# Sample attention: the cached window rows loaded as runs of neighbouring rows, 8 KB to a partition

## The chip, the core and the metric

The kernel runs on one core of a Trainium2 chip, as one launch. The metric is the device time of that launch in microseconds (us): the median of several runs. The engines named below are PE (TensorE, matrix multiply; PEld its weight loads), ACT (ScalarE), DVE (VectorE), POOL (GpSimd) and SP (SyncE, which here only issues transfers). "Lnnn" is a line of the kernel before.

## The reference, cut to what matters

One layer of a decoder with three attention branches, for a prompt of 2048 tokens and for eight decoding samples of eight new tokens each. The part touched here is the dilated window attention of the samples. For each sample there is a cache of 2048 past key rows and value rows of 256 floats (4 heads x 64, 1 KB to a row), to which the eight new rows are appended:

```
k_cat = concatenate([cache_win_k, kb], axis=1)          # (8, 2056, 4, 64)
for w, r in ((128, 1), (512, 4), (2048, 16)):
    idx = 2048 + arange(8)[:, None] - r * arange(w // r + 1)[None, :]
    kg, vg = k_cat[:, idx], v_cat[:, idx]               # 129 keys for each new token
    s = einsum('bthd,btkhd->bhtk', q, kg) * 64 ** -0.5
    p, lse = masked_softmax_stats(s, idx >= 0)
    o = einsum('bhtk,btkhd->bthd', p, vg)
out = sum over the three patterns of softmax(lse) * o
```

The three patterns together are one softmax over the union of the rows, in which a row counts as many times as patterns name it. Of rows 0 to 1535 only the pattern with stride 16 reads any: for token t the rows 16q + t, so over the eight tokens the first eight rows of every sixteen. Rows 1536 to 2047 are all read. That makes 768 + 512 = 1280 cached rows a sample.

## The kernel before, in words

The launch runs in three stages: input projection and prompt attention (to about 1075 us of the profile), sample attention (about 1075 to 1500 us), and the output projection. The change is in the second stage, `sample_attention`.

**The main loop.** Sample attention is written as 32 steps (NPAIR), four to a sample; a step handles 2048 past positions of the latent attention (two "page loads" l = 2n and 2n + 1, each 1 MB of latent rows). In step n PE scores the step's keys (L2217, `dec_scores`), multiplies the probabilities of step n - 1 with their values (L2255, `dec_outs`) and turns the new probabilities (L2242, `dec_p_turned`). ACT takes the exponentials (L2425) and copies the turned probabilities out (L2418, `dec_pT`). DVE turns the keys of step n + 1 (L2497, L2499), takes the maximum of the scores (`maxima`, L2505) and accumulates (L2530, L2531). POOL issues the indirect page loads (L2141, L2146), each of the latter once PE has finished with the buffer. Order on each engine is the order of the text; semaphores tie them.

**The riders.** The window attention of one sample rides on some steps (RIDES = {3: 0, 6: 1, 9: 2, 13: 3, 16: 4, 19: 5, 23: 6, 26: 7}). In step 3, for example, PE turns the key rows of sample 0 (`turn_rows`, L2271) directly after the probabilities, then does that step's values, then scores the window (`score_rows`, L2297); in step 4 it turns the window probabilities and multiplies them with the value rows (`value_rows`, L2319 to L2327). `turn_rows` waits for win_k_loaded (K_LOADS), `value_rows` for win_v_loaded (V_LOADS). ACT and DVE copy the turned key rows out (L2412, L2522).

**Where the rows lie.** `k_rows` and `v_rows` hold ten tiles of 128 rows: partition p of tile m is one row of 1 KB. Tiles 0 to 5 hold the 768 sparse rows: partition 16t + k of tile g is row 256g + 16k + t. Tiles 6 to 9 hold rows 1536 to 2047, 128 neighbouring rows to a tile. The loads are issued by SP in `load_rows`: for each array and sample, eight transfers of 96 KB for the sparse rows (one for each t, to 16 partitions, L2059) and one of 512 KB for the rest (L2061). `load_window(s)` issues the loads of K, `mem_kT`, then of V, `v_new` and `mem_v`; for sample 0 it waits for PE to have finished three page loads (pv_done), for the others until the former sample's rows are used.

**Counts and mask.** `win_mult` (a table of the host, 32 rows of 1288 columns, the last 8 for the new rows, in the order of the tiles) says how often each row counts for each token. It is laid into `ways`, which for the time is the memory of `winT`, and `win_mask` (0 or -1e30) into `ways_mask`: six transfers (L2082 to L2085) after three fills by POOL (L2150, L2151, L2156). In step 1 DVE, after building the window queries (L2542), raises `ways` to at least 1 (L2547); ACT takes the logarithm (L2466); in step 2 DVE adds the scaled logarithm to the mask (`window_mask`, L2551). From then on `ways_mask` is added to the window scores (L2513).

Names used below: WIN_TILES = 8 (the tiles handled by both halves of PE's rows), REST_TILES = 2, HALF = 4, Q = 64, W = 32.

## Time and profile before

| | |
|---|---|
| median of 3 runs | 1857.37 us (1856.45 to 1861.85) |
| span of the profiled execution | 1910.3 us |
| own time of the profiled execution | no other figure than its span is given |
| PE busy | 1800.9 us, 94% of the span |
| DVE, ACT, POOL busy | 1079.4, 810.4, 414.3 us |
| mean TensorE clock granted | 0.983 of full speed |
| data moved | 281.58 MB in 296108 packets |

The page and the views come from one profiled execution on core 0. Times in them are microseconds from the start of the span. A row of the timeline gives start, duration, engine, line, operation, output and inputs, how many instructions it merges, and in brackets how long the engine was idle before and on whom it waited. A matmul's end is modelled; that of an ACT or DVE instruction is recorded. SPq and POOLq rows are the issuing of transfers.

### The profile page before, as it was taken

The numbers are of one execution on the slowest core, as the hardware profiler recorded it, in microseconds if no ns is written. First come the engines' busy times: TensorE is split into PE (matmuls) and PEld (weight loads), VectorE is DVE, ScalarE is ACT, GpSimd is POOL, SyncE is SP. The second block draws the span as 40 slices with busy tenths as digits, with TensorE's granted clock in tenths as the row PEclk, the third lists the DMA queues.
The fourth block names the chain that finished last, engine by engine and source line by source line (L and its number), as shares of the span: only waits on it lengthen the run. The fifth ranks groups of instructions, "written<-read, shape, count | busy, mean of one in ns | idle before, by whom it ended". The sixth has DMA issues, their size and how long they took to land. (4 is left out here: it accounts for less than half of the span.)

```text
span 1910.3 us, 46581 instructions
## 1 busy us (share of the span) xinstructions
PE 1800.9 (94%) x18256; PEld 1373.5 (72%) x18256; DVE 1079.4 (57%) x2808; ACT 810.4 (42%) x1778; POOL 414.3 (22%) x567
## 2 busy tenths in 40 slices
PE   7999999998999899999999689989999889999998
PEld 6988988766787666767676455555555678888886
DVE  5443433787745676667776466656656844333342
ACT  5332322887823455565655132222222533333332
POOL 0101101265012221133012322222222311211110
PEclk9999999999999999999999799999999999999999
DMA  8746554733476420112002588978976574444442
GB/s 301 178 100 139 117 116 105 239 115 117 132 196 183 150 60 18 45 54 58 19 26 95 193 239 243 251 245 243 257 224 218 159 198 132 133 126 128 147 132 66
DMA packets 296108, 281.58 MB, mean 147 GB/s; under 512 B 139976, under 2 KB 256536, under 8 KB 287000
## 3 DMA queue, kind: packets, MB, share of 16 engines
q1 hardware_dynamic: 277576, 186.60, 38.2%
q0 software_dynamic: 18352, 92.44, 13.1%
q8 instruction: 130, 2.13, 0.5%
q14 instruction: 50, 0.41, 0.1%
HBM read 215.09 MB, written 55.48 MB: 142 GB/s over the span
## 5 line engine op out<-in xcount | busy, mean ns | idle before, releaser
L104 PE MATMUL proj_acc<-proj_w_hi,proj_x_hi 128*128 128x512 f32 (+2 forms) x512 | 182.0, 355 | 10.8 <-DVE proj_x_lo L362 8.3
L105 PE MATMUL proj_acc<-proj_w_lo,proj_x_hi 128*128 128x512 f32 (+2 forms) x512 | 181.6, 355 | 0.0
L106 PE MATMUL proj_acc<-proj_w_hi,proj_x_lo 128*128 128x512 f32 (+2 forms) x512 | 181.4, 354 | 0.0
L1857 DVE CUSTOM_DVE_ANT_0 mla_probs<-mla_scores,keep_in_rms 128x512 f32<-128x512 f32 x192 | 124.8, 687 | 59.2 <-PE mla_scores L1731 58.9
L1807 ACT ACTIVATE mla_probs<-mla_probs,mla_bias 128x256 f32<-128x256 f32 (+15 forms) x128 | 152.9, 1196 | 8.2 <-DVE mla_bias L1861 7.0
L1731 PE MATMUL mla_scores<-prompt_kr_parts,mla_q_parts 64*128 64x512 f32 (+3 forms) x640 | 134.2, 366 | 0.0
L104 PEld LDWEIGHTS proj_acc<-proj_w_hi,proj_x_hi 128*128 128x128 f32 x512 | 97.1, 190 | 22.2 <-issue 8.3
L2425 ACT ACTIVATE dec_probs<-dec_scores,sample_nb 128x1024 f32<-128x1024 f32 x32 | 35.6, 1113 | 173.7 <-DVE sample_nb L2506 148.5
L105 PEld LDWEIGHTS proj_acc<-proj_w_lo,proj_x_hi 128*128 128x128 f32 x512 | 97.2, 190 | 10.6
L106 PEld LDWEIGHTS proj_acc<-proj_w_hi,proj_x_lo 128*128 128x128 f32 x512 | 97.0, 189 | 10.4
L884 ACT ACTIVATE win_probs<-win_probs,win_rec 128x256 f32<-128x256 f32 (+1 forms) x192 | 86.6, 453 | 20.3 <-DVE win_rec L920 19.8
L1756 PEld LDWEIGHTS mla_turned<-host_ident,mla_probs 64*128 64x128 f32 x2180 | 80.0, 140 | 15.1 <-ACT mla_probs L1807 8.3
L2217 PE MATMUL dec_scores<-dec_keysT,sample_q_lat 32*64 32x256 f32 x2048 | 78.4, 394 | 12.4 <-issue 12.0
L1731 PE MATMUL mla_scores<-mla_even_k_hi,mla_q_parts 64*128 64x512 f32 (+3 forms) x320 | 79.4, 405 | 9.6 <-DVE mla_lowest L1857 7.7
L1756 PE MATMUL mla_turned<-host_ident,mla_probs 64*128 64x64 f32 x2180 | 84.4, 224 | 3.6 <-ACT mla_probs L1807 3.6
L104 PE MATMUL fin_gate<-fin_wg_hi,fin_x_hi 128*128 128x512 f32 x224 | 87.2, 389 | 0.0
L106 PE MATMUL fin_gate<-fin_wg_hi,fin_x_lo 128*128 128x512 f32 x224 | 87.2, 389 | 0.0
L105 PE MATMUL fin_gate<-fin_wg_lo,fin_x_hi 128*128 128x512 f32 x224 | 87.1, 389 | 0.0
L1857 DVE CUSTOM_DVE_ANT_0 mla_probs<-mla_scores,mla_mask 128x256 f32<-128x256 f32 (+3 forms) x128 | 57.7, 488 | 46.7 <-PE mla_scores L1731 46.1
L2217 PE MATMUL dec_scores<-late_turned,sample_q_lat 32*64 32x256 f32 x1920 | 75.5, 389 | 8.8 <-issue 8.1
L1670 POOL CAST mla_q_parts<-host_buf 128x256 fp32r<-128x256 f32 x31 | 12.3, 397 | 312.9 <-DMA host_buf<-mla_qr 163.1
L1819 ACT ACTIVATE prompt_q_nope<-mla_turned 128x512 f32<-128x512 f32 x72 | 42.5, 593 | 87.4 <-PE mla_turned L1756 85.5
(467 smaller groups left out, 4505.7 us busy)
## 6 DMA issues: line engine op xcount, KB each, us to landing
featT<-proj_blocks SPq DMA_DIRECT2D x68, 180.0 KB, 4.9
win_v_tile<-wv_out SPq DMA_DIRECT2D x75, 128.0 KB
memory_x_raw<-in_xT SPq DMA_DIRECT2D x17, 512.0 KB, 5.5
proj_rows<-in_x SPq DMA_DIRECT2D x17, 512.0 KB, 3.7
late_ckv<-in_xT SPq DMA_DIRECT2D x17, 512.0 KB, 6.6
late_ckv<-in_x SPq DMA_DIRECT2D x17, 512.0 KB, 3.7
y_out<-host_buf POOLq DMA_DIRECT2D x16, 512.0 KB, 6.4
late_ckv<-late_ckv SPq DMA_DIRECT2D x248, 32.0 KB, 1.8
```

What stands on the lines that cost most here:

```text
L104: pe.matmul(out, lh, rh, start=start, stop=False)
L105: pe.matmul(out, lh, rl, start=False, stop=False)
L106: return pe.matmul(out, ll, rh, start=False, stop=stop)
L884: act.activation(pr, pr, ACT.Exp, bias=low[:, h:h + 1], scale=-1.0, accum_out=total[:, h:h + 1]).then_inc(exp_done, 1)
L1670: pool.tensor_copy(qn_hi[:, v, :], qn_raw[:, u % 2, :]).then_inc(q_high, 1)
L1731: mm = pe.matmul(scores[:, at % 3, 0:n], lhs[rows, :], rhs[rows, :], start=a == 0, stop=a == len(parts) - 1)
L1756: mm = pe.transpose(turned[:, r % 2, lane, (kb * 2 * QB + w) * 64:(kb * 2 * QB + w + 1) * 64], probs[rows, u % 2, w, src * P:(src + 1) * P ...
L1807: act.activation(row, row, ACT.Exp, bias=bias[:, at:at + 1], scale=-1.0, accum_out=total[:, at:at + 1]).then_inc(exp_done, 1)
L1819: act.activation(dst, src, ACT.Copy).then_inc(turned_act, 1)
L1857: dve.tensor_tensor_reduce(probs[:, u % 2, w, c * CH:c * CH + wide], scores[:, n % 3, 0:wide], add, -MLA_SCALE, -LOWEST, ALU.add, ALU.min, ...
L2217: mm = pe.matmul(out, lhs, rhs, start=k == 0, stop=k == CB)
L2425: act.activation(probs[:].rearrange("p j (r k) -> p r j k", r=4), scores[:, :, 0:2 * P].rearrange("p r (j k) -> p r j k", k=UNIT), ACT.Exp ...
```

## The change

The rows lie otherwise in `k_rows` and `v_rows`. Partitions 0 to 95 now hold in tiles 0 to 7 the eight neighbouring rows 16q to 16q + 7, partitions 96 to 127 the eight rows from 1536 + 8(q - 96), and tiles 8 and 9 hold the last 256 rows, two to a partition. Each array is loaded with three transfers: 96 pieces of 8 KB, 32 pieces of 8 KB, 128 pieces of 2 KB. The rows are the same 1280 and so are the bytes.

Since the host's table keeps its order, DVE brings the counts into the new order: they are loaded to the memory of `pT_win` and `restT` (three transfers in place of six; `win_mask` is no longer loaded), six copies write `ways`, and the mask is made from the counts by two tensor_scalar instructions. Three fills by POOL become fills of other sizes. ACT's logarithm waits for ways_link 8 in place of 1.

```
-    SPARSE, WIN_TILES, REST_TILES = 6, 8, 2
+    WIN_TILES, REST_TILES = 8, 2
+    SPARSE, STRIDE, EACH = 96, 16, 16
+    DENSE_AT = SPARSE * STRIDE
+    REST_AT = DENSE_AT + (P - SPARSE) * WIN_TILES
...
+    counts, rest_counts = pT_win[:].rearrange("p k j q -> p (k j q)"), restT[:].rearrange("p c n -> p (c n)")[:, 0:REST]
...
-    K_LOADS, V_LOADS = (DEC_T + 2) * 16, (DEC_T + 3) * 16
+    K_LOADS, V_LOADS = (3 + 1) * 16, (3 + 2) * 16
...
         def load_rows(dst, name, s, loaded):
-            sparse = io[name][s, 0:SPARSE * 256, :].rearrange("(g k s) c -> s k g c", k=16, s=16)
-            for t in range(DEC_T):
-                sp.dma_start(dst[16 * t:16 * t + 16, 0:SPARSE, :], sparse[t]).then_inc(loaded, 16)
-            dense = io[name][s, SPARSE * 256:, :].rearrange("(g p) c -> p g c", p=P)
-            sp.dma_start(dst[:, SPARSE:, :], dense).then_inc(loaded, 16)
+            sparse = io[name][s, 0:DENSE_AT, :].rearrange("(q t) c -> q t c", t=STRIDE)
+            sp.dma_start(dst[0:SPARSE, 0:WIN_TILES, :], sparse[:, 0:WIN_TILES, :]).then_inc(loaded, 16)
+            dense = io[name][s, DENSE_AT:REST_AT, :].rearrange("(q t) c -> q t c", t=WIN_TILES)
+            sp.dma_start(dst[SPARSE:, 0:WIN_TILES, :], dense).then_inc(loaded, 16)
+            rest = io[name][s, REST_AT:, :].rearrange("(q t) c -> q t c", t=REST_TILES)
+            sp.dma_start(dst[:, WIN_TILES:, :], rest).then_inc(loaded, 16)
...
-        for dst, name in ((ways, "win_mult"), (ways_mask, "win_mask")):
-            sp.dma_start(dst[0:W, 0:512], io[name][:, 0:512]).then_inc(ways_loaded, 16)
-            sp.dma_start(dst[Q:Q + W, 0:512], io[name][:, 512:1024]).then_inc(ways_loaded, 16)
-            sp.dma_start(dst[0:W, 512:], io[name][:, 1024:]).then_inc(ways_loaded, 16)
+        for half in (0, Q):
+            sp.dma_start(counts[half:half + W, :], io["win_mult"][:, 0:MULT_REST]).then_inc(ways_loaded, 16)
+        sp.dma_start(rest_counts[0:W, :], io["win_mult"][:, MULT_REST:]).then_inc(ways_loaded, 16)
...
-        pool.memset(ways, 1.0).then_inc(ways_set, 1)
-        pool.memset(ways_mask[:], 0.0).then_inc(ways_set, 1)
+        pool.memset(counts, 1.0).then_inc(ways_set, 1)
+        pool.memset(rest_counts, 1.0).then_inc(ways_set, 1)
...
-                act.wait_ge(ways_link, 1)
+                act.wait_ge(ways_link, WAYS_MOVED + 2)
...
-            dve.wait_ge(ways_loaded, 96)
+            dve.wait_ge(ways_loaded, 48)
+            for half in range(2):
+                rows, tiles = slice(half * Q, (half + 1) * Q), slice(half * HALF, (half + 1) * HALF)
+                by_tile = ways[rows, 0:HALF * P].rearrange("p (m q) -> p m q", q=P)
+                sparse = counts[rows, 0:MULT_DENSE].rearrange("p (g t k) -> p t g k", g=GROUPS, k=EACH)[:, tiles, :, :]
+                dve.tensor_copy(by_tile[:, :, 0:SPARSE].rearrange("p m (g k) -> p m g k", k=EACH), sparse).then_inc(ways_link, 1)
+                dense = counts[rows, MULT_DENSE:].rearrange("p (q t) -> p t q", t=WIN_TILES)[:, tiles, :]
+                dve.tensor_copy(by_tile[:, :, SPARSE:], dense).then_inc(ways_link, 1)
+            rest = rest_counts[:, 0:REST_TILES * P].rearrange("p (q t) -> p t q", t=REST_TILES)
+            dve.tensor_copy(ways[:, HALF * P:WAYS - DEC_T].rearrange("p (m q) -> p m q", q=P), rest).then_inc(ways_link, 1)
+            link(dve.tensor_copy(ways[:, WAYS - DEC_T:], rest_counts[:, REST - DEC_T:]), ways_link, WAYS_MOVED)
+            link(dve.tensor_scalar(ways_mask[:], ways, 1.0, -NEG, ALU.min, ALU.mult), ways_link, WAYS_MOVED + 1)
             dve.tensor_scalar(ways, ways, 1.0, None, ALU.max).then_inc(ways_link, 1)
...
         def window_mask():
             dve.wait_ge(ways_log, 1)
-            dve.scalar_tensor_tensor(ways_mask[:], ways, 1.0 / ATT_SCALE, ways_mask[:], ALU.mult, ALU.add).then_inc(ways_link, 1)
-            dve.wait_ge(ways_link, 2)
+            link(dve.tensor_scalar(ways_mask[:], ways_mask[:], NEG, None, ALU.add), ways_link, WAYS_MOVED + 3)
+            link(dve.scalar_tensor_tensor(ways_mask[:], ways, 1.0 / ATT_SCALE, ways_mask[:], ALU.mult, ALU.add), ways_link, WAYS_MOVED + 4)
```

`link` lets an instruction raise a semaphore and makes DVE wait for it before its next instruction. Here MULT_DENSE = 768, MULT_REST = 1024, GROUPS = 6 and WAYS_MOVED = 6.

## Rows read from the trace of the kernel before

**Rows 1.** Waits, 1110 to 1480 us: engine, line, releaser; us in total, times, longest.
```profile
PE dec_scores L2271 <- DMA dec_mem_kT<-in_mem_kT: 4.0, 1, 4.0
PE dec_outs L2327 <- DMA dec_mem_v<-in_mem_v: 2.5, 1, 2.5
```
**Rows 2.** Timeline of PE, steps 2 to 4.
```profile
1112.52 3.51 PE L2217 MATMUL dec_scores<-dec_keysT,sample_q_lat 32*64 32x256 f32 x64
1116.98 1.98 PE L2217 MATMUL dec_scores<-dec_keysT,sample_q_lat 32*64 32x256 f32 x64
1122.27 0.71 PE L2242 MATMUL dec_p_turned<-host_ident,dec_probs 64*128 64x64 f32 x16
...
1127.01 1.97 PE L2271 MATMUL dec_scores<-host_ident,dec_k_rows 64*128 64x64 f32 x32 [4.04 <-DMA dec_mem_kT<-in_mem_kT]
...
1145.81 1.95 PE L2327 MATMUL dec_outs<-dec_v_rows,dec_pT_win 128*64 128x256 f32 x16 [2.55 <-DMA dec_mem_v<-in_mem_v]
```
**Rows 3.** Timeline of ACT, steps 2 to 8.
```profile
1110.62 1.11 ACT L2425 ACTIVATE dec_probs<-dec_scores,sample_nb 128x1024 f32<-128x1024 f32 x1 [3.22 <-DVE sample_nb L2506]
...
1121.01 1.11 ACT L2425 ACTIVATE dec_probs<-dec_scores,sample_nb 128x1024 f32<-128x1024 f32 x1 [7.31 <-issue]
...
1126.48 1.02 ACT L2418 ACTIVATE dec_pT<-dec_p_turned 128x1024 f32<-128x1024 f32 x1 [4.09 <-remote]
...
1145.14 1.11 ACT L2425 ACTIVATE dec_probs<-dec_scores,sample_nb 128x1024 f32<-128x1024 f32 x1 [2.30 <-DVE sample_nb L2506]
...
1156.72 1.11 ACT L2425 ACTIVATE dec_probs<-dec_scores,sample_nb 128x1024 f32<-128x1024 f32 x1 [5.82 <-DVE sample_nb L2506]
...
1168.64 1.11 ACT L2425 ACTIVATE dec_probs<-dec_scores,sample_nb 128x1024 f32<-128x1024 f32 x1 [5.43 <-DVE sample_nb L2506]
...
1189.13 1.11 ACT L2425 ACTIVATE dec_probs<-dec_scores,sample_nb 128x1024 f32<-128x1024 f32 x1 [2.30 <-DVE sample_nb L2506]
...
1198.09 1.11 ACT L2425 ACTIVATE dec_probs<-dec_scores,sample_nb 128x1024 f32<-128x1024 f32 x1 [5.82 <-DVE sample_nb L2506]
```
**Rows 4.** Timeline of POOL, the last page issue of steps 2, 3 and 6.
```profile
1113.30 0.95 POOL L2141 DMA_INDIRECT dec_kr<-in_cache_kr,sample_rows_of  x1 [0.30 <-issue]
...
1124.45 0.95 POOL L2141 DMA_INDIRECT dec_kr<-in_cache_kr,sample_rows_of  x1 [0.30 <-issue]
...
1172.08 0.95 POOL L2141 DMA_INDIRECT dec_kr<-in_cache_kr,sample_rows_of  x1 [0.30 <-issue]
```
**Rows 5.** Timeline of PE, the values of step 6.
```profile
1174.04 3.25 PE L2255 MATMUL dec_outs<-late_ckv,dec_pT 128*64 128x256 f32 x27 [0.58 <-issue]
```
**Rows 6.** Timeline of SP, first loads of sample 0's key rows.
```profile
1110.07 3.63 SPq L2059 DMA_DIRECT2D dec_k_rows<-in_win_k  x8
```
**Rows 7.** DMA view, 1184 to 1200 us: rate in 40 slices of 0.4 us; a queue's share.
```profile
GB/s 82 31 108 202 243 200 90 154 31 18 64 202 192 241 136 143 131 118 125 292 356 351 343 353 295 149 128 118 141 128 154 143 151 146 146 143 136 133 156 253
...
q1 hardware_dynamic: 2818, 2.59, 89.1%
```
**Rows 8.** Timeline of DVE, steps 1 to 3.
```profile
1103.15 0.56 DVE L2547 TENSOR_SCALAR dec_winT<-dec_winT 128x776 f32<-128x776 f32 x1
...
1109.11 1.23 DVE L2505 TENSOR_REDUCE dec_gmax<-dec_scores 128x1 f32<-128x1024 f32 x1 [0.21 <-PE dec_scores L2217]
...
1119.50 1.22 DVE L2505 TENSOR_REDUCE dec_gmax<-dec_scores 128x1 f32<-128x1024 f32 x1 [0.90 <-PE dec_scores L2217]
```
**Rows 9.** Single lines of DVE: duration ns min/median/max, first and last start, form.
```profile
L2522 DVE COPY dec_winT<-dec_scores x16: 680/691/692, 1128.2 to 1449.6; 128x512 f32<-128x512 f32 x16
L2522 DVE COPY dec_restT<-dec_scores x16: 278/282/286, 1133.9 to 1453.4; 128x128 f32<-128x128 f32 x16
...
L2535 DVE COPY dec_acc_win<-dec_outs x8: 424/425/426, 1147.8 to 1464.7; 128x256 f32<-128x256 f32 x8
```
**Rows 10.** Windows of steps 11 and 12: us, engines' busy, PEclk, DMA share, GB/s.
```profile
1239.20:1250.90 11.70, 10.37 (x196) 6.21 (x194) 7.24 (x10) 2.44 (x5) 3.84 (x5) 1.00 0.93 289
1250.90:1264.00 13.10, 11.79 (x196) 6.55 (x192) 7.23 (x10) 2.37 (x4) 3.78 (x5) 0.87 0.49 184
```

More of the change, by code:

```diff
@@ L1958, in sample_attention @@
     AHEAD = 8
-    SPARSE, WIN_TILES, REST_TILES = 6, 8, 2
+    WIN_TILES, REST_TILES = 8, 2
+    SPARSE, STRIDE, EACH = 96, 16, 16
+    DENSE_AT = SPARSE * STRIDE
+    REST_AT = DENSE_AT + (P - SPARSE) * WIN_TILES
     REST = REST_TILES * P + DEC_T
     WAYS = WIN_TILES * P // 2 + REST
+    GROUPS = SPARSE // EACH
+    MULT_DENSE, MULT_REST = GROUPS * P, WIN_TILES * P
     MEM = slice(Q + W, Q + 2 * W)
@@ L2048, in sample_attention @@
     loads_of = lambda l: 32 * (l // AHEAD + (1 if l % AHEAD >= EARLY else 0))
-    PAST_LINKS, WIN_LINKS = 9, 13
-    K_LOADS, V_LOADS = (DEC_T + 2) * 16, (DEC_T + 3) * 16
+    PAST_LINKS, WIN_LINKS, WAYS_MOVED = 9, 13, 6
+    K_LOADS, V_LOADS = (3 + 1) * 16, (3 + 2) * 16
     rider_before = lambda n: RIDES.get(n - 1)
@@ L2155, in gpsimd @@
         pool.wait_ge(q_zero, 1)
-        pool.memset(ways_mask[Q:, WAYS - DEC_T:], NEG).then_inc(ways_set, 1)
+        pool.memset(rest_counts[Q:, REST - DEC_T:], 0.0).then_inc(ways_set, 1)
         for l in range(AHEAD + 2, NP):
```

## The prediction

> **What bounds the kernel now.** I read the shares of busy time first: PE is busy for 94% of the span, so what counts is where PE stands still. Next the chain of waits over the whole span; within sample attention it runs through PE's matmuls almost throughout, with one foreign piece, the landing of sample 0's value rows. Then the waits of the stretch in which window rows are loaded. They name a DMA as PE's releaser only twice, both times for sample 0: 4.0 us for the key rows and 2.5 us for the value rows [rows 1]. For samples 1 to 7 no wait of PE, DVE or ACT ends with these loads. So eight samples' loads get quicker, but only sample 0's are waited for. The reader is to see in [rows 2] where the two gaps stand: behind the turned probabilities of step 3, and ahead of the window values of step 4.
>
> A wait that is read off an idle time can be too large or too small, so I price both by the period of the main loop, start of one exponential to the start of the next [rows 3]. Step 3 to 4 takes 1145.14 - 1121.01 = 24.13 us; the same pair of steps for sample 1 (6 to 7), where the rows are there in time, takes 1189.13 - 1168.64 = 20.49. Step 4 to 5 takes 11.58, its twin 7 to 8 takes 8.96. So the first gap is worth 3.6 us and the second 2.6, together **6.2 us**.
>
> Why 3.6 and not the 4.04 of the gap: in step 3 ACT's copy of the turned probabilities starts only at 1126.48, though PE's records of the turning end at 1122.98. The same hold shows without any wait for rows: in step 6 PE's values resume at 1174.04 [rows 5]. Both times it ends about 1.05 us after POOL's last page issue (1124.45 + 0.95 = 1125.40, then 1126.48; 1172.08 + 0.95 = 1173.03, then 1174.04) [rows 3 to 5]. So in step 3 PE would have been held until 1126.5 anyway, and the rows came 0.5 us later. What early rows give is that their turning (1.97 us) is issued within the hold rather than behind it; step 6 shows just that.
>
> **Part 1, the transfers.** SP issues 3 transfers in place of 9 for each of 16 arrays. Eight sparse ones take 3.63 us to issue [rows 6], 0.45 each; 6 fewer save 2.7 us an array on SP. SP's time lies beside all else except for sample 0, where K, then V, are issued while PE runs towards them.
>
> The bytes are the same; the rate is not. In 1184 to 1200 us only window rows move. The 14 slices from 1194.0 on, in which the eight sparse transfers of V run, show 118 to 156 GB/s, and 14 x 0.4 us x 0.14 = 0.78 MB are just their bytes. The five slices from 1192.0, with the 512 KB transfer to 128 partitions, also in pieces of 1 KB, show 295 to 356 GB/s [rows 7]. The queue is busy meanwhile (89.1%), so it is the kind of transfer that is slow, not a lack of it. Whether few partitions or the 16 KB distance of the rows in DRAM makes the sparse ones slow, these rows can't part: both differ. The new transfer goes to 96 partitions in pieces of 8 KB but keeps the 16 KB distance. I take 350 GB/s. K with its memory keys is 1536 KB, 4.5 us; a page load issued in that time (about 1.1 MB) shares the rings, 3.3 us; with 2 us for issue and first bytes K is in by about 1120, against PE's need at 1122.3. V needs 4.5 us more, 1124.5, against 1143.3. Both gaps go: **-6.2 us**. Bounds: 0 (rates stay) and -6.6 (both idle times in full, 4.04 + 2.55).
>
> Here the Trainium skill has a rule that bears on which of the two it is. Its page "SBUF — State Buffer", section "Door 1: The DMA port swizzle", says in short that a DMA's bandwidth hangs on how many of SBUF's 16 ports the partitions written reach, four neighbouring partitions to a port, with another 32 partitions on the same one. By it 16 partitions reach four ports and 0 to 95 all sixteen; the slow slices would be the ports' doing and the new transfer free of it. By DRAM distance it would stay slow. The trace's two rates agree with the rule, but don't prove it.
>
> What becomes late next: with K in time, the hold by POOL's issues; with V in time, nothing: PE ends its scores of step 4 at 1143.3, and the exponentials it needs next are done by 1146.3.
>
> **Part 2, counts and mask on DVE.** Step 1 gets six copies and a tensor_scalar. From [rows 9] a copy costs 282 ns for 128 elements a partition, 425 for 256, 691 for 512, so 1.04 ns an element; these read PSUM, the new ones SBUF with strides. Two of 384 elements at 0.56, two of 128 at 0.28, one of 256 at 0.43, one of 8 at 0.15: 2.26 us. The tensor_scalar of 128x776 is 0.56 [rows 8]. Instructions of DVE overlap by some 0.08 us; less six overlaps and with three short waits of `link` it is **2.4 us**. Bounds: 1.7 if the copies run at the rate of the tensor_scalar (0.73 ns an element), 5.0 if strides double them. Nearest are the copies.
>
> Queued behind it on DVE are the keys of step 3 and the maximum of step 2, which had 0.21 us of idle ahead [rows 8]; PE's turned probabilities of step 2 wait for it by way of ACT, and they had started directly after the values. So PE gets late by 2.2 us there. Part of it is given back: in step 2 PE's 64 matmuls took 3.51 us where the next 64 took 1.98 [rows 2], since POOL's last issue of that step ends at 1114.25 [rows 4] and holds PE as above; PE's new wait, to about 1114.2, lies over this hold. That returns up to 1.5 us. In step 2 `window_mask` gets one more tensor_scalar, 0.6 us with its wait. DVE's own chain is then 2.2 + 0.6 = 2.8 late, less the 0.90 idle ahead of step 3's maximum [rows 8]: 1.9 us. PE's own lateness is 0.7 to 2.2. I take **+2.0 us** that reach step 3; bounds +0.7 and +4.7.
>
> On ACT the logarithm starts 3 us later; ahead of the exponentials of step 2 ACT had 3.22 us of idle [rows 3] and these move by 2.2 too, so it costs nothing, and if the cover were gone it would be about the same 2 us again, not more. POOL's fills are 1024 and 264 columns in place of two of 776: less, and PE is not behind them. Three transfers of counts go on SP (1.4 us less of issue), whose landing DVE awaited without idle.
>
> The Trainium skill, in the same section of the same page, speaks against this part: it says that accesses which leave a 16-byte line of SBUF at each element pay a penalty. Of the 1288 elements copied the 256 dense ones are read 32 bytes apart; doubling these would be an estimate of 0.3 us more, 2.3 in place of 2.0. No row here shows such a read.
>
> **Sum.** -3.6 - 2.6 + 2.0 = **-4.2 us** in the profiled execution, of 1910.3. The timed runs are 2.8% shorter than the profiled span; that does not change 4 us visibly. 1857.4 - 4.2 = **1853.2 us**.
>
> **The rivals.**
>
> *Rates stay (16 KB distance).* K and V land as before, at 1127 and 1145.7. For it: the distance is kept. Against: the sparse pieces get 8 times longer. Part 2's lateness then vanishes in the waits for rows. Time: -0, 1857.4.
>
> *K's gap gives little.* PE is held to 1126.5 in any case, later still with part 2, and should the turning not slip under the hold, K gives only 0.5 us. For it: hold and idle are not told apart by the records of step 3. Against: steps 6 and 3 differ by 3.6. Time: -0.5 - 2.6 + 2.0 = -1.1, 1856.3.
>
> *The clock gives more.* Rings freed of slow packets let PE's small gaps shrink, and the stretches at half clock go. Step 12 takes 13.1 us with a clock of 0.87 where step 11 takes 11.7 at 1.00 [rows 10]; in the granted clock there are four such stretches between 1150 and 1480. Price 4 x 1.4 = 5.6 more, -9.8: 1847.6. For it: one more stretch, at 1127.0, follows PE's wait for K directly. Against: the four stand behind no wait for rows.
>
> *The clock takes more (slower).* The same mechanism the other way: PE now idles some 2 us ahead of step 2's turning, and denser bursts of transfers fall beside each rider; if each of the eight samples brings one stretch at half clock that was not there, 8 x 1.4 - 4.2 = +7.0: 1864.4. It decides from three stretches on. For it: the clock fell right after the 4.04 us idle. Against: the idles of the riders 1 to 7 are not touched.
>
> **How the numbers follow.** About 0.3%, 5.6 us, is what a measurement of this kernel can tell from no change. Forecast (-4.2, its own spread -1.5 to -7) 0.48; rates stay 0.12; K gives little 0.13; clock gives more 0.17; slower 0.10. Faster by over 0.3%: 0.16 of the fourth case and 0.14 of the forecast's upper end, 0.30. Slower by over 0.3%: 0.09. Within: 0.61. Range: from the clock case, 1847.5, to 1860.5, which takes in the rates that stay and DVE's upper bound (-1.1 + 2.7 and something over), and leaves out most of the slower case.
>
> **What would show it.** Right: no wait of PE for `mem_kT` or `mem_v`; step 3 to 4 about 20.5 us and 4 to 5 about 9.0; the maximum of step 2 about 2.2 us later than now, that of step 3 about 2; sparse rates near 350 GB/s; packets under 2 KB fewer by 20480. Wrong: a rate still near 140 GB/s; copies of 1 us and more, so that step 2 to 3 is stretched by over 4 us; steps of the riders 1 to 7 that change in length at all, since I let none of them move; more or fewer stretches at half clock.

## The result, and the profile after

The changed kernel takes 1869.4 us (median of 7 runs, 1865.0 to 1874.1) against 1856.7 us of the kernel before on the same chip: ratio 1.0071, interval 1.0052 to 1.0089. It is 12.7 us **slower**. The forecast was 1853.2 us, and the range ended at 1860.5.

One thing has to be said before any row is compared. The execution whose profile the prediction read spans 1910.3 us, where the timed runs take 1857. The kernel before was profiled again in the first experiment (`before_again`). That execution spans 1856.8 us, as the timed runs do. From here on "before" means that execution; the rows of [rows 1 to 10] stand beside it only where they mislead.

The waits of PE in 1115 to 1450 us, which holds steps 3 to 26, before:

```profile
PE dec_scores L2217 <- issue: 6.2, 5, 2.7
PE dec_p_turned L2242 <- ACT dec_probs L2425: 1.3, 1, 1.3
PE dec_outs L2255 <- issue: 0.6, 1, 0.6
```

and after:

```profile
PE dec_scores L2223 <- issue: 9.0, 11, 1.8
PE dec_outs L2261 <- issue: 5.5, 3, 2.4
PE dec_p_turned L2248 <- issue: 1.7, 1, 1.7
PE dec_p_turned L2248 <- ACT dec_probs L2431: 0.2, 1, 0.2
```

The columns are the releaser, the total in us, the times and the longest. Neither has a row with `mem_kT` or `mem_v`, the two waits of [rows 1]. What grew is "issue", idle time of PE that no semaphore explains.

I took the main loop apart by the period of [rows 3], start of one exponential to the start of the next. The starts that bound the parts, before:

```profile
1116.73 1.11 ACT L2425 ACTIVATE dec_probs<-dec_scores,sample_nb 128x1024 f32<-128x1024 f32 x1 [7.47 <-DVE sample_nb L2506]
...
1134.58 1.11 ACT L2425 ACTIVATE dec_probs<-dec_scores,sample_nb 128x1024 f32<-128x1024 f32 x1 [2.82 <-DVE sample_nb L2506]
...
1394.86 1.11 ACT L2425 ACTIVATE dec_probs<-dec_scores,sample_nb 128x1024 f32<-128x1024 f32 x1 [8.53 <-DVE sample_nb L2506]
```

and after:

```profile
1117.24 1.11 ACT L2431 ACTIVATE dec_probs<-dec_scores,sample_nb 128x1024 f32<-128x1024 f32 x1 [7.93 <-DVE sample_nb L2512]
...
1134.74 1.11 ACT L2431 ACTIVATE dec_probs<-dec_scores,sample_nb 128x1024 f32<-128x1024 f32 x1 [2.48 <-DVE sample_nb L2512]
...
1408.41 1.11 ACT L2431 ACTIVATE dec_probs<-dec_scores,sample_nb 128x1024 f32<-128x1024 f32 x1 [7.12 <-DVE sample_nb L2512]
```

These are the starts of steps 3, 4 and 26. Steps 0 to 3 take 41.9 us before and 44.7 after, steps 3 to 26 take 278.1 and 291.2, steps 26 to 31 take 58.1 both times. So 13.0 of the 15.8 us stand in steps 3 to 26, in which the rows of samples 1 to 7 are loaded and which the prediction had left alone. Step 3 to 4, from which it wanted 3.6 us, takes 17.85 before and 17.50 after. Step 4 to 5, from which it wanted 2.6, takes 14.75 before and 10.95 after, but not by a wait for rows: before, PE stands there for 2.7 us marked "issue" (1140.49 to 1143.20), and from 1142.4 on the clock is at half for 6.8 us; its twin, step 7 to 8, takes 9.1.

The windows of steps 3 to 26 (us, PE busy, its weight loads, DVE, ACT and POOL busy, clock, DMA share, GB/s), before:

```profile
1116.73:1394.86 278.13, 268.65 (x5113) 170.87 (x5111) 194.09 (x314) 83.77 (x162) 87.42 (x93) 0.99 0.97 287
```

and after:

```profile
1117.24:1408.41 291.17, 272.71 (x5113) 171.97 (x5111) 194.17 (x314) 83.80 (x163) 87.70 (x93) 0.99 0.88 270
```

PE idles 9.5 us before and 18.5 after, and is 4.1 us longer over the same 5113 matmuls. DVE, ACT and POOL do the same work in the same time. The DMA engines are less busy and move fewer GB/s, so their mean load doesn't explain the loss. Most of the 4.1 us isn't slower matmuls: the end of a matmul is modelled, and part of a stop counts as busy. Taken from start to start, matmul by matmul, the 13.0 us stand with 10.1 at the stops over 0.5 us of either kernel, 0.5 in the stretches at half clock and 2.4 in smaller pieces between.

### The profile page after: what moved, and what is told of

The parts are those of the page before. It is cut to its first block and busy times, and to the rows that moved or that the text cites. A ratio compares the mean times of both kernels' runs of the same rounds, so it can differ in the third digit from the quotient of the medians.

```text
span 1872.4 us, 46490 instructions
## 1 busy us (share of the span) xinstructions
PE 1776.3 (95%) x18256; PEld 1361.3 (73%) x18256; DVE 1082.3 (58%) x2816; ACT 809.2 (43%) x1778; POOL 415.6 (22%) x567
## 2 busy tenths in 40 slices
DMA packets 278043, 281.53 MB, mean 150 GB/s; under 512 B 138392, under 2 KB 234440, under 8 KB 266888
## 3 DMA queue, kind: packets, MB, share of 16 engines
q8 instruction: 130, 2.13, 0.5%
## 5 line engine op out<-in xcount | busy, mean ns | idle before, releaser
L1756 PEld LDWEIGHTS mla_turned<-host_ident,mla_probs 64*128 64x128 f32 x2180 | 80.3, 140 | 14.4 <-ACT mla_probs L1807 7.3
L2223 PE MATMUL dec_scores<-dec_keysT,sample_q_lat 32*64 32x256 f32 x2048 | 71.9, 405 | 6.2 <-DVE dec_krT L2505 3.3
```

Source lines behind the costliest of these rows:

```text
L1756: mm = pe.transpose(turned[:, r % 2, lane, (kb * 2 * QB + w) * 64:(kb * 2 * QB + w + 1) * 64], probs[rows, u % 2, w, src * P:(src + 1) * P ...
L2223: mm = pe.matmul(out, lhs, rhs, start=k == 0, stop=k == CB)
```

## What a gap looks like

Three of the twelve gaps over 0.5 us in steps 3 to 26 of the changed kernel, in the timeline of PE:

```profile
1187.89 1.89 PE L2261 MATMUL dec_outs<-dec_more,dec_pT 128*64 128x256 f32 x14 [2.04 <-issue]
...
1270.11 0.69 PE L2223 MATMUL dec_scores<-dec_krT,sample_q_rot 32*64 32x256 f32 x15 [1.83 <-issue]
...
1391.84 0.81 PE L2261 MATMUL dec_outs<-dec_more,dec_pT 128*64 128x256 f32 x5 [2.35 <-issue]
```

Each stands in the middle of a row of like matmuls whose operands were there for the ones before. The DMA view of a narrow window ahead of the third, 1388.8 to 1389.0 us, has a visitor:

```profile
q1 hardware_dynamic: 13, 0.04, 85.1%
q8 instruction: 1, 0.02, 48.1%
```

The queue named "instruction" moves one piece of 16 KB there; in the records of the trace it starts at 1388.9 and takes 1.54 us. PE stands from 1389.48 and resumes at 1391.84, 1.4 us after it has ended. For the other two it is 1185.0 + 1.31 and 1267.5 + 1.26, with 1.5 and 1.4 us to the resumption. Before, after and in the eight experiments in which SP doesn't wait for its loads there are 45 gaps over 0.5 us in steps 3 to 26, and each ends 1.27 to 1.71 us after such a transfer has ended.

The second thing is stronger. Count PE's matmuls from the first of the stage's exponentials on. Gaps over 0.5 us stand ahead of these numbers (gap in us behind each):

```
before          961 2.7            2732 0.9  3363 0.6                              5639 2.1
after           961 1.1  1088 1.7  1593 0.6  1720 2.0  2732 0.9  3237 1.8  4122 1.1
                4499 0.6 4626 1.7  5259 0.6  5384 2.4  5639 0.7
rows_only       1720 2.3 2478 1.9  4122 1.1  4499 0.6  4626 2.0  5384 2.1  5639 0.9
counts_only     961 1.6  1088 1.7  1216 1.7  2732 0.9  3237 3.9                    5639 2.1
pieces_4k       2478 0.8 2732 0.7                                                  5639 0.8
pieces_2k                                                                          5639 0.6
pieces_1k       1216 0.7 2732 0.9  4122 0.5  5259 0.6                              5639 1.4
no_rows_...     4373 1.0                                                           5639 0.5
keys_8k_...     961 0.5  1593 1.2  5384 1.5                                        5639 0.7
change_with_2k                                                                     5639 0.9
```

Different kernels stop at the same matmuls, and these lie 125 to 128 apart or a multiple of some 126.5: places of the program, not of time. With a weight load to each matmul that is 253 of PE's instructions and the few waits between them. So PE runs through a block of its program, and the next block isn't there yet. The page "Runtime: NRT & Kernel Launch" of the Trainium skill, section "Instruction fetch mechanics", says that an engine's program streams in blocks of 16 KB, 256 instructions, over a DMA queue of its own; the trace agrees (130 pieces, 2.13 MB, some 40 of them while PE does the 5113 matmuls of steps 3 to 26, and the spacing). The same section says that the cost is mostly hidden. Here it is in `no_rows_after_first` (2 gaps, 1.6 us), and not in the changed kernel.

The trace shows the lateness itself too. Take the 40 pieces of this queue that start between matmuls 552 and 5387 in `no_rows_after_first`, the kernel without the loads of samples 1 to 7, and ask of each how long after PE has passed the same matmul it starts in another kernel. The piece ahead of the stop at 961 starts there at matmul 855; with 2 KB pieces at 863, after at 947, before at 961. More than 2 us late are 16 of the 40 after (the latest by 5.9 us), 15 in `rows_only` (7.8), 7 before (5.7), and none with 2 KB (1.8). The last column of the table behind the experiments has them all.

Some of the stretches of low clock begin at the gaps: of two windows of 5 us in the changed kernel, the one with the end of the gap at 1391.84 in it runs at a mean granted clock of 0.75, that is partly at 1.2 GHz in place of 2.4 (columns: us, busy us of PE, its weight loads, DVE, ACT, POOL, clock, DMA share, GB/s).

```profile
1385.00:1390.00 5.00, 4.49 (x93) 2.56 (x90) 4.00 (x6) 2.07 (x4) 0.00 (x0) 1.00 1.07 205
1390.00:1395.00 5.00, 3.17 (x53) 1.98 (x60) 2.00 (x3) 0.00 (x0) 0.00 (x0) 0.75 1.01 194
```

## The experiments

**The kernel before, again.** No edit.

> The unchanged kernel before, for a trace whose span fits its timed runs: the span that the prediction was read from is 1910.3 us, its timed runs are 1849.8 to 1862.7. If that profiled execution was a stretched one, the new span is 1850 to 1862 us, and the copies of turned probabilities behind POOL's issues start 0.75 us after the turning in nearly all of the 32 steps, as they do in the kernel after, not 1.3 to 4.2 us as in half of the steps of the first trace. Step 3 to 4 and step 4 to 5 then show what the waits for sample 0's rows are worth in a normal execution: the first trace says 3.6 and 2.6 us; if they are artefacts of it, step 3 to 4 takes 17.3 to 17.5 us and 4 to 5 about 9 to 11, as in the kernel after. Step 1 to 2: about 10.6 us by the first trace, about 16 if the late own_head transfer (5.3 us of DVE's idle in the kernel after) is there too.

Measured: 1857.7 us, ratio 1.0011 (0.9996 to 1.0026), span 1856.8. No wait for `mem_kT` or `mem_v`, and no hold: ACT's copy of the turned probabilities starts 0.04 us after the last matmul of the turning in every step, where in the first profile it came up to 3.5 us later. PE's timeline in step 3:

```profile
1117.98 0.72 PE L2242 MATMUL dec_p_turned<-host_ident,dec_probs 64*128 64x64 f32 x16
1118.54 1.18 PE L2271 MATMUL dec_scores<-host_ident,dec_k_rows 64*128 64x64 f32 x32
1119.82 3.67 PE L2255 MATMUL dec_outs<-dec_more,dec_pT 128*64 128x256 f32 x32
```

The key rows of sample 0 are turned directly behind the probabilities, where [rows 2] has 4.04 us of waiting. Their loads start earlier against the need. SP:

```profile
1101.85 3.63 SPq L2059 DMA_DIRECT2D dec_k_rows<-in_win_k  x8
```

That is 16.7 us ahead of the turning at 1118.54; in the first profile it was 12.9 (1110.07 [rows 6] to 1122.98). Step 1 to 2, in which they are issued, took 10.7 us there and takes 17.1 here. Both gaps that the prediction wanted to win, and the hold behind POOL's issues, belonged to that first execution. Step 4 to 5, expected at 9 to 11 us, takes 14.75, for the stop and the clock named above.

**Transfers without DVE's part, and DVE's part without the transfers.** `rows_only` has the three transfers and the new places of the rows, but the table comes from the host in the new order and the mask is loaded as before. `counts_only` keeps the nine transfers and has DVE's copies and the mask made from the counts.

```
rows_only:
-    rows = [16 * (16 * g + p % 16) + p // 16 for g in range(6) for p in range(P)] + list(range(1536, WIN + DEC_T))
+    rows = [16 * q + m if q < 96 else 1536 + 8 * (q - 96) + m for m in range(8) for q in range(P)]
+    rows += [1792 + 2 * q + m for m in range(2) for q in range(P)] + list(range(WIN, WIN + DEC_T))
counts_only, load_rows:
+            sparse = io[name][s, 0:6 * 256, :].rearrange("(g k s) c -> s k g c", k=16, s=16)
+            for t in range(DEC_T):
+                sp.dma_start(dst[16 * t:16 * t + 16, 0:6, :], sparse[t]).then_inc(loaded, 16)
...
```

> The transfers of the change alone: rows laid out and loaded as in the kernel after, but the host's table of counts is written in the new order, so that counts and mask are loaded as before and DVE's six copies and two tensor_scalar instructions are not there. Theory DVE (the rearrangement of counts ahead of step 2's maximum costs the 12.7 us): faster than before by what the rows' wait is worth, 1850 to 1857 us. Theory pieces (8 KB pieces of the window rows hold up other transfers, PE's instructions above all, in each rider): slower than before by most of the 12.7 us, 1863 to 1869, with gaps of PE of 1 to 2.4 us in the steps behind the riders. If both share, 1857 to 1863.

> The other half of the change alone: row layout and row transfers as before; counts loaded to the spare buffers, copied by six DVE copies of the same sizes (without a reordering, since the layout is the old one) and the mask made by two tensor_scalar instructions. Theory DVE: 1866 to 1872 us. Theory pieces: 2 to 5 us over before, 1859 to 1862, step 1 to 2 longer by some 3 us and step 2 to 3 by at most 1.

Measured: `rows_only` 1867.95 us, ratio **1.0069** (1.0046 to 1.0091); `counts_only` 1858.9 us, 1.0013 (0.9993 to 1.0033). The transfers alone give the whole loss. DVE's part costs nothing that can be told; step 1 to 2, which was expected some 3 us longer with it, takes 16.9 us against 17.1. The window of steps 3 to 26 in `rows_only` and two of its gaps:

```profile
1118.82:1406.07 287.25, 273.21 (x5113) 172.83 (x5111) 194.07 (x314) 83.77 (x162) 87.41 (x93) 0.98 0.89 274
```

```profile
1185.59 3.43 PE L2259 MATMUL dec_outs<-dec_more,dec_pT 128*64 128x256 f32 x14 [2.32 <-issue]
1228.94 0.68 PE L2221 MATMUL dec_scores<-late_turned,sample_q_lat 32*64 32x256 f32 x11 [1.87 <-issue]
```

The first is the "x14" of the changed kernel at 1187.89: the same matmul, another kernel. Stretches at 1.2 GHz in the granted clock begin at 1185.8 and 1230.1 us, 0.2 and 1.2 us behind the ends of these two.

**Shorter pieces.** The layout is that of the change; the length of a piece differs, and with it the number of transfers of an array: 9 with 2 KB, 5 with 4 KB, 17 with 1 KB (the last 256 rows stay at 2 KB), against 3. So the pace differs too at which SP queues the bytes: an array's 1280 KB in 1.3 us with 8 KB pieces and in about 5 us with 2 KB. All three have the host's order, as `rows_only`. The lines of the 2 KB kernel (with 4 and 1 KB pieces the slices t:t + 2 change likewise):

```
+            for t in range(0, WIN_TILES, 2):          # 4 in pieces_4k, 1 in pieces_1k
+                sp.dma_start(dst[0:SPARSE, t:t + 2, :], sparse[:, t:t + 2, :]).then_inc(loaded, 16)
+                sp.dma_start(dst[SPARSE:, t:t + 2, :], dense[:, t:t + 2, :]).then_inc(loaded, 16)
...
```

> As the kernel with the transfers alone (new layout, counts ordered by the host), but rows in pieces of 2 KB: for both the sparse and the dense part four transfers, each for two of the eight tiles, to the same 96 and 32 partitions; 9 transfers an array. Theory pieces: the loss that the 8 KB pieces bring is gone or at most a third of it is left, 1853 to 1859 us. If it is the spread over 96 partitions or the higher rate as such that hurts, it stays as slow as with 8 KB pieces. Theory DVE: no difference between 2 KB and 8 KB beyond 3 us.

> New layout, counts ordered by the host, window rows in pieces of 4 KB (the 8 tiles in two transfers for 96 partitions and two for 32, 5 transfers an array). Theory A, the longer a piece, the longer PE's 16 KB instruction transfers are put off: between the 2 KB (1847.9) and the 8 KB pieces (1868.0), 1852 to 1862 us, with some gaps of PE over 0.5 us that end 1.3 to 1.6 us after an instruction transfer. Theory B, only pieces above 4 KB are put through in larger turns (by the Trainium skill, page 'DMA: Bandwidth & Descriptors', small descriptors are packed to some 4 KB): as fast as with 2 KB, 1846 to 1850 us.

> New layout, counts ordered by the host, window rows but the last 256 in pieces of 1 KB (17 transfers an array, to 96 and 32 partitions each). If the gain of the 2 KB pieces over before is the spread over 96 partitions in place of 16, it stays: 1845 to 1851 us, and the sparse rows move at 300 GB/s or more. If it is the size of the piece, the time returns to that of before, 1853 to 1860 us; SP's 8 more issues an array (3.6 us) are hidden in either case but for sample 0.

Measured: 2 KB **1847.9 us, 0.9961** (0.9945 to 0.9977); 4 KB 1854.6, 0.9988 (0.9970 to 1.0005); 1 KB 1851.2, 0.9971 (0.9956 to 0.9987). The same bytes to the same places, and the time moves by 1.1% between 8 and 2 KB. 2 KB is better than the 1853 to 1859 that was expected; 4 KB lies in the range of theory A and outside that of theory B; 1 KB lies at the upper edge of what the spread over partitions was to give. Steps 3 to 26 with 2 KB:

```profile
1119.83:1386.68 266.85, 263.03 (x5113) 167.99 (x5111) 194.16 (x314) 83.77 (x162) 87.44 (x93) 1.00 0.85 295
```

PE idles 3.8 us in place of 18.5, the clock is full throughout, and PE's busy time is 9.7 us less. From start to start of the matmuls, 17.2 of the 24.3 us between the two stand at the stops over 0.5 us, 3.3 in stretches at half clock and 3.8 in smaller pieces. In most steps the period is 8.86 us, or 17.32 with a rider.

Hardware queue 1, which carries the rows, in 1130 to 1400 us (packets, MB, the time that its packets took as a share of 16 engines), and, where a row stands for them, the median us from the issue of a sparse transfer of keys to its landing. Before:

```profile
q1 hardware_dynamic: 25008, 23.66, 43.3%
...
dec_k_rows<-in_win_k SPq DMA_DIRECT2D x54, 96.0 KB, 4.0
```

After:

```profile
q1 hardware_dynamic: 9328, 23.66, 39.7%
...
dec_k_rows<-in_win_k SPq DMA_DIRECT2D x6, 768.0 KB, 6.7
```

With 4 KB:

```profile
q1 hardware_dynamic: 11568, 23.66, 36.4%
...
dec_k_rows<-in_win_k SPq DMA_DIRECT2D x13, 384.0 KB, 4.6
```

With 2 KB:

```profile
q1 hardware_dynamic: 16048, 23.66, 29.8%
...
dec_k_rows<-in_win_k SPq DMA_DIRECT2D x28, 192.0 KB, 3.2
```

With 1 KB:

```profile
q1 hardware_dynamic: 25073, 23.72, 31.8%
...
dec_k_rows<-in_win_k SPq DMA_DIRECT2D x56, 96.0 KB, 3.0
```

A single packet of 8 KB on this queue takes 564 ns (median in the trace after; the fastest 307), one of 2 KB takes 84 ns with 2 KB pieces: per KB 71 and 42 ns. So the rows in 8 KB pieces occupy the DMA engines nearly as long as in the narrow 1 KB pieces of before. The page "Perfetto Trace Analysis" of the Trainium skill, section "DMA Optimizations", says that batching from 2 KB to 4 or 8 KB can improve throughput much; here the share grows from 29.8 to 36.4 and 39.7% for the same bytes, and the measurement decides.

**No rows after sample 0.** `no_rows_after_first` loads the window rows once; samples 1 to 7 are computed with sample 0's. That part of the input is left out.

```
+            if s:
+                sp.sem_inc(win_k_loaded, 48)
+            else:
+                load_rows(k_rows, "win_k", s, win_k_loaded)
...
```

> New layout, counts ordered by the host, 8 KB pieces, but the window rows are loaded for sample 0 alone; for samples 1 to 7 the old rows are used again (that part of the input is left out, so it isn't the reference's result). Its time is the floor that any way of loading the rows can reach. Theory: the 8 KB loads cost by putting off PE's instructions, so without them the gaps of PE in steps 4 to 26 go and the time is at or a little below that of the 2 KB pieces, 1843 to 1849 us. If gaps and a time above 1860 stay, the loads are not the cause.

Measured: 1848.7 us, 0.9962 (0.9946 to 0.9978), the same as with 2 KB pieces. With 2 KB the loads of samples 1 to 7 cost nothing that can be told.

**The change with 2 KB pieces.** `change_with_2k` is the changed kernel, DVE's counts and mask included, with the loop of `pieces_2k`.

> The whole change as it is (counts copied and mask made by DVE), with one edit: rows in pieces of 2 KB, 9 transfers an array. The halves add: 8 KB pieces cost about 20 us against 2 KB (1868.0 - 1847.9), DVE's part 0 to 3. Expected 1847 to 1853 us, and at most 3 us from the kernel whose counts the host orders. If DVE's part is the worse half in this setting, over 1856.

Measured: **1848.1 us, 0.9960** (0.9941 to 0.9979), 7 us better than the kernel before in the same comparison (1855.0) and better than the change. Steps 3 to 26 take 267.5 us, with one gap over 0.5 us.

**Keys at 8 KB, values at 2 KB.**

```
+            each = WIN_TILES if loaded is win_k_loaded else 2
```

> New layout, counts ordered by the host; key rows in 8 KB pieces as in the change, value rows in 2 KB pieces. Theory pieces: each array's 8 KB pieces do their own part of the harm, so the time lies about half way between 1847.9 (both 2 KB) and 1868.0 (both 8 KB), 1855 to 1861 us, with PE's gaps left behind the key loads. If it takes both arrays one behind the other for an instruction transfer to come late, under 1851.

Measured: 1854.1 us, 0.9981 (0.9969 to 0.9993): between the two, nearer to 2 KB than the 1855 to 1861 that was expected. The longest gap but one stands behind a key load, issued at 1166.2 to 1167.6:

```profile
1176.03 1.11 PE L2223 MATMUL dec_scores<-late_turned,sample_q_lat 32*64 32x256 f32 x29 [1.18 <-issue]
```

**8 KB pieces, one transfer at a time.** The sparse rows in two transfers of 48 partitions, and SP waits for each landing before it issues the next transfer of the array (`before` is the count that the former samples leave). This was to tell whether an instruction block is late because it waits for its turn behind one long piece, or because many long pieces are queued.

```
+            for j in range(2):
+                sp.dma_start(dst[48 * j:48 * j + 48, 0:WIN_TILES, :], sparse[48 * j:48 * j + 48, 0:WIN_TILES, :]).then_inc(loaded, 16)
+                sp.wait_ge(loaded, before + 16 * j + 16)
...
```

> New layout, counts ordered by the host, all rows in 8 KB pieces as in the change, but never more than three of them queued for a DMA engine: the sparse part as two transfers to 48 partitions, and SP waits for each transfer to land before it issues the next. Theory turns: an instruction transfer waits for the piece that is being moved, whatever stands behind it, so pacing doesn't help and the time stays at 1864 to 1870 us. Theory queue: it waits for all that is queued, so pacing takes away over half of the loss, under 1858 us.

Measured: 1894.5 us, 1.0218 (1.0192 to 1.0245), which neither theory expected. The loads became a chain of landings, and the values, last in SP's order, came too late (waits, 1100 to 1480 us):

```profile
PE dec_outs L2335 <- DMA dec_mem_v<-in_mem_v: 29.2, 6, 7.9
```

That wait covers most of what was to be seen. What shows beside it leans to the second theory: in steps 3 to 26 there are 3 stops marked "issue" (3.0 us) and 3 pieces of PE's program over 2 us late, with pieces of 8 KB, where `rows_only` has 7 stops (10.8 us) and 15 late pieces. But PE's waits for rows also give a late piece time to arrive, and the rows come more thinly. The question which of the two makes the block late **stays open**; so it isn't shown that the length of a piece does it rather than the bytes that SP queues at once, which grew together in all runs but this one.

All of them in one view (steps and gaps from one profiled execution each; the gaps of single executions vary, so a difference of one or two tells nothing; the last column counts the pieces of PE's program, of 40, that start over 2 us late against `no_rows_after_first`):

```
kernel             ratio    interval          steps 0-3  3-26   gaps >0.5 us   q1 share  late
before             1.0011   0.9996 to 1.0026   41.9      278.1   4,  6.3        43.3%     7
after              1.0071   1.0052 to 1.0089   44.7      291.2  12, 15.2        39.7%    16
rows_only          1.0069   1.0046 to 1.0091   44.8      287.3   7, 10.8        39.8%    15
counts_only        1.0013   0.9993 to 1.0033   42.3      282.0   6, 11.9        44.3%     7
pieces_4k          0.9988   0.9970 to 1.0005   45.0      272.3   3,  2.2        36.4%    15
pieces_2k          0.9961   0.9945 to 0.9977   45.0      266.9   1,  0.6        29.8%     0
pieces_1k          0.9971   0.9956 to 0.9987   42.4      271.5   5,  4.1        31.8%     4
no_rows_after_...  0.9962   0.9946 to 0.9978   42.2      267.2   2,  1.6         6.4%     0
change_with_2k     0.9960   0.9941 to 0.9979   43.2      267.5   1,  0.9        33.0%     0
keys_8k_...        0.9981   0.9969 to 0.9993   43.3      272.7   4,  3.9        34.3%     8
halves_8k_paced    1.0218   1.0192 to 1.0245   42.3      308.6   3,  3.0 *      28.6%     3
```

\* Only the stops marked "issue"; the waits for `mem_v` and `mem_kT` come on top.

## Why the prediction was wrong, by its own steps

**"I let none of them move" (steps of the riders 1 to 7): the step that failed.** The prediction priced the loads of samples 1 to 7 at nothing since no wait of an engine ends with them, neither before nor after. That is still so, and they cost 13 us all the same: they make the blocks of PE's own program come late, and that wait has no semaphore, only the word "issue". The shorter pieces show it (same bytes, same places, 24 us less in steps 3 to 26 with 2 KB than after), `rows_only` shows that no other part of the change is needed, and leaving the loads out shows the floor. The prediction's slower rival had the right sign and stage (1864.4 us), but another mechanism: it let idle time and bursts bring the clock down. After, two stretches at half clock fall in steps 3 to 26 (from 1150.2 and 1392.5, 3.4 us each), each behind a gap; before there is one, of 6.8 us, from 1142.4, which is within the gap of 2.7. They are a by-product, and not more than before. One of the prediction's own signs of being wrong came true here: the steps of the riders 1 to 7 changed in length.

**The waits for sample 0's rows, 3.6 + 2.6 us: not there.** "The timed runs are 2.8% shorter than the profiled span; that does not change 4 us visibly" was the mistake of reading. A profiled execution 53 us longer than the timed runs had 53 us of something in it, and both gaps [rows 1, 2] and the hold "1.05 us after POOL's last page issue" [rows 3 to 5] were of that kind. In the execution that fits the timed runs the twin pairs that gave 24.13 against 20.49 us are both at 17.3 to 17.9, and no wait of PE ends with these rows. The term is 0 to 0.5 us, not 6.2. (Step 4 to 5 did get 3.8 us shorter after, 14.75 to 10.95; that is a shorter stop for a block of the program and no half clock behind it, and right for another reason than the one given.)

**DVE's counts and mask, +2.0 us: the work is there, the loss isn't.** The timeline of DVE in step 1, after:

```profile
1096.56 0.35 DVE L2557 COPY dec_winT<-dec_pT_win 64x384 f32<-64x384 f32 x1 [1.33 <-DMA dec_restT<-in_win_mult]
1096.84 0.27 DVE L2559 COPY dec_winT<-dec_pT_win 64x128 f32<-64x128 f32 x1
...
1097.71 0.29 DVE L2561 COPY dec_winT<-dec_restT 128x256 f32<-128x256 f32 x1
1097.92 0.16 DVE L2562 COPY dec_winT<-dec_restT 128x8 f32<-128x8 f32 x1
1098.12 0.57 DVE L2563 TENSOR_SCALAR dec_ways_mask<-dec_winT 128x776 f32<-128x776 f32 x1
1098.72 0.57 DVE L2564 TENSOR_SCALAR dec_winT<-dec_winT 128x776 f32<-128x776 f32 x1
1099.20 2.37 DVE L2503 STREAM_TRANSPOSE dec_keysT<-dec_more 128x1024 f32<-128x1024 f32 x2
```

From the first copy to the keys it is 2.64 us, of which the raising (0.5) was there before [rows 8]: 2.1, against 2.4 worked out. The copies from SBUF take 0.35 us for 384 elements and 0.29 for 256, where the prediction had 0.56 and 0.43 by the copies from PSUM of [rows 9]; only three of the six overlap with the next, which ate part of the difference. The prediction's estimate from the Trainium skill, 0.3 us more for reads 32 bytes apart, finds its rows now: 64x128 takes 0.27 us so and 0.21 read side by side (`counts_only`), 0.06 us each, 0.1 for both. And the chain doesn't begin where I had it. The prediction read that DVE awaited the landing of the counts "without idle"; that was so in the first profile alone. In the one that fits DVE waits in step 1, before

```profile
1099.08 0.56 DVE L2547 TENSOR_SCALAR dec_winT<-dec_winT 128x776 f32<-128x776 f32 x1 [4.00 <-DMA dec_ways_mask<-in_win_mask]
```

for 4.00 us and after for 1.33 us, and the three transfers of the mask are missing there: with three transfers the wait is 1.3 to 1.5 us in three kernels, with six 3.2 to 5.7 us in seven others. So both reach the keys at about the same time, 1099.56 and 1099.20. `counts_only` measures the whole part at +0.13%, not to be told from nothing.

**Rates: "I take 350 GB/s": not reached on average.** The queue's packets of 23.66 MB take 39.7% of the engines' time in place of 43.3: 221 GB/s for what was 202 (23.66 MB over that share of 270 us). Page loads run beside them in most of that time, so these aren't the rates of a transfer alone, of which the prediction spoke. The Trainium skill's rule of the ports ("SBUF — State Buffer", section "Door 1: The DMA port swizzle"), which the prediction weighed, agrees with the runs where the piece is short: 1 KB pieces to 96 partitions take 31.8% where 1 KB pieces to 16 take 43.3%, 276 GB/s for 202, in transfers of 96 KB both times. The number of partitions was the slow thing, not the distance of 16 KB in DRAM, which all these layouts keep; and the 8 KB piece gives most of it away again.

**SP's issues of the counts and POOL's fills at nothing: not right.** In step 1 the chain of work that ended last runs through both. Before:

```profile
1085.16 0.76 POOL dec_winT L2150
...
1089.99 9.06 DMA dec_ways_mask<-in_win_mask
```

and after:

```profile
1083.28 0.97 POOL dec_pT_win L2156
...
1086.49 10.05 DMA dec_restT<-in_win_mult
```

From the first fill to the last issue it is 4.8 us before and 3.2 after, from there to DVE's first instruction 9.1 and 10.1, from that to the keys 0.5 and 2.6: together 14.4 and 15.9. So DVE's 2.1 us stand in the chain in full, and fewer fills and issues ahead of it give 1.6 back; what the landing adds varies between kernels (9.1 to 11.3 us). ACT's logarithm shows in neither chain. Packets under 2 KB fell by 22096 (256536 to 234440; 20480 forecast).

**What is not explained.** Steps 0 to 3 take 42 to 45 us in different kernels, 3 of the 15.8 us, without order by piece or by part; they contain the chain just shown, whose landing takes from 9.1 us (before) to 11.3 us (2 KB pieces), and DVE's waits for small landings in step 1 vary between 1.3 and 5.7 us. Why they vary is open. And the kernel before has gaps too, with 1 KB pieces (4 gaps, 6.3 us; in `counts_only` 6, 11.9 us), where short pieces to 96 partitions leave few. Its transfers reach 16 partitions and occupy the queue longest (43 to 44%), so how long the DMA engines are occupied may count beside the length of a piece. That isn't shown: with 4 KB pieces the share is 36.4%, less than before, and 15 blocks are late against 7. How the two act together wasn't measured.

## What to carry to other kernels

Compare the span of a profiled execution with the timed runs before reading a single wait from it; where they differ by more than the gain that is looked for, take another profile. A load that nobody waits for can still cost time if PE's program is long and unrolled, since the blocks of that program come by DMA too: look for idle time of PE marked "issue" in the middle of like matmuls, and for the instruction queue beside it. Try the length of the pieces and with it the number of transfers (here 1, 2, 4, 8 KB) as a size like any other: fewer and longer isn't the safe side.

## What the hardware showed that I had not expected

- PE runs out of program at fixed matmuls, some 126.5 apart, for 0.5 to 3.9 us; it resumes 1.27 to 1.71 us after a 16 KB piece of the instruction queue has ended. In steps 3 to 26 this adds up to 0.6 us with window pieces of 2 KB and to 10.8 (`rows_only`) and 15.2 (after) with 8 KB.
- Those 16 KB pieces themselves take hardly longer: median 1.05 us after and 0.99 with 2 KB. They start later: up to 5.9 us after and 1.8 with 2 KB. What holds them back ahead of their start the trace doesn't show. The page "DMA: Bandwidth & Descriptors" of the Trainium skill, section "Queues, rings and completion order", says that an engine takes turns between its queues a packet of some 9 to 17 descriptors at a time. By it, an estimate, a turn of the rows' queue would be 9 x 0.56 = 5 us and more at 8 KB and 9 x 0.084 = 0.8 us at 2 KB. That fits the order of the runs from 8 to 2 KB and roughly the latest starts (5.9 and 1.8 us); it doesn't give the gaps of the kernel before, and no run here shows such a turn.
- The same 8 KB packet takes 564 ns (median) on the hardware queue and 309 ns on the software queue of the page loads, in the same stretch.
